# A hybrid decoder layer on eight cores: half of the merge gate moved between the key products

## The edit

The `ga` weights are put ahead of `q` in the order of the pieces. `og` is computed in steps 3 and 4 of the key stage, each half of it as one whole product, `ga` in steps 5 and 6, and `q` in step 7. ScalarE writes the sigmoids of `ga` to two staging tiles, from which SyncE stores them to device memory (0.25 MB each); they are loaded back into `gates` before the pieces of `gp`. The `gb` products take the places that the `ga` products had. The weight splits on both engines and the portions of taps are moved with them. The removal of `half_product`, which nothing calls any more, and the declarations of `ga_d` in device memory and of the semaphore `ga_stored` are left out below.

```diff
@@ -44,8 +44,8 @@
-PIECES = [(name, i, half) for name, i in [("k", 0), ("og", 0), ("og", 1), ("q", 0)] for half in range(2)]
-PIECES += [(name, i, half) for name in ("v", "ga", "gb") for i in range(2) for half in range(2)]
+PIECES = [(name, i, half) for name, i in [("k", 0), ("og", 0), ("og", 1), ("ga", 0), ("ga", 1), ("q", 0)] for half in range(2)]
+PIECES += [(name, i, half) for name in ("v", "gb") for i in range(2) for half in range(2)]
 PIECES += [(name, i, half) for name in ("gp", "cp") for i in range(2) for half in range(2)]
@@ -60,14 +60,14 @@
 USES[SLOT_CONV] = (PIECES.index(("cp", 0, 0)), len(PIECES), PIECES.index(("gp", 1, 1)))
-PIECE_SLOT = [0, 1, 2, 3, 2, 3, 2, 3, 2, 3, 0, 1]
+PIECE_SLOT = [0, 1] + [2, 3] * 6 + [0, 1]
 while len(PIECE_SLOT) < len(PIECES):
...
-USED = [PIECES.index(p) for p in (("og", 0, 0), ("og", 1, 0), ("q", 0, 0), ("k", 0, 0))]
+USED = [PIECES.index(p) for p in (("og", 0, 0), ("og", 1, 0), ("ga", 0, 0), ("ga", 1, 0), ("k", 0, 0), ("q", 0, 0))]
@@ -108,8 +108,9 @@
 BANK_USES = [(("T", 0, 0), 0), (("T", 0, 1), 1), (("T", 1, 0), 2), (("T", 1, 1), 3)]
-FILLS = ((("C", 0),), (("C", 1),), (("C", 2), ("C", 3)), (("og", 0),), (), (("og", 1),), (("q",), ("E", 1)), (("E", 2), ("E", 3)))
-FILL_BANK = {("C", 0): 2, ("C", 1): 7, ("C", 2): 2, ("C", 3): 7, ("og", 0): 7, ("og", 1): 2, ("q",): 7,
+FILLS = ((("C", 0),), (("C", 1),), (("C", 2), ("C", 3)), (("og", 0),), (("og", 1),), (("ga", 0),),
+         (("ga", 1), ("E", 1)), (("q",), ("E", 2), ("E", 3)))
+FILL_BANK = {("C", 0): 2, ("C", 1): 7, ("C", 2): 2, ("C", 3): 7, ("og", 0): 7, ("og", 1): 2, ("ga", 0): 7, ("ga", 1): 2, ("q",): 7,
              ("E", 1): 0, ("E", 2): 1, ("E", 3): 0}
@@ -123,8 +124,8 @@
 BANK_USES += [(("M", _d), _d % 4) for _d in (6, 7)] + [(("LV", 6), 6), (("LV", LEVELS), 7)]
-BANK_USES += [(("v", 0), 4), (("S", 0), 0), (("v", 1), 5), (("S", 1), 1), (("ga", 0), 2), (("O", 0), 6), (("O", 1), 7)]
-BANK_USES += [(("ga", 1), 4), (("mean",), 3), (("gb", 0), 0), (("var",), 5), (("oT", 0), 1), (("oT", 1), 2), (("gb", 1), 3), (("rs",), 5)]
+BANK_USES += [(("v", 0), 4), (("S", 0), 0), (("v", 1), 5), (("S", 1), 1), (("gb", 0), 2), (("O", 0), 6), (("O", 1), 7)]
+BANK_USES += [(("mean",), 3), (("gb", 1), 0), (("var",), 5), (("oT", 0), 1), (("oT", 1), 2), (("rs",), 5)]
 BANK_USES += [(("gp", 0), 6), (("gp", 1), 4), (("cp", 0), 7), (("cp", 1), 5), (("yT", 0), 0)]
@@ -367,6 +369,7 @@
         gate_w, bias_lo = at("gate_w", 192, [P, GATE], FR), at("bias_lo", 194, [P, GATE])
+        gate_stage = [at(f"gate_stage{i}", kb, [P, GATE]) for i, kb in enumerate((194, 32))]
         ones_f = at("ones_f", 110, [P, P])
@@ -735,8 +739,18 @@
             residual(7)
+            def store_gate(i):
+                sp.wait_ge(*evacuated("ga", i))
+                if i:
+                    sp.wait_ge(ga_stored, 16)
+                sp.dma_start(ga_d[i, :, :], gate_stage[i][:, :]).then_inc(ga_stored, 16)
             for p in range(2, piece("q", 0, 1) + 1):
+                if p == piece("q"):
+                    store_gate(0)
                 load_piece(p)
+            store_gate(1)
             for k in range(4, KT):
@@ -746,6 +760,10 @@
             for p in range(N_EARLY, len(PIECES)):
+                if p == piece("gp"):
+                    sp.wait_ge(ga_stored, 32)
+                    sp.dma_start(gates[:, 0:2, :], ga_d[:, :, :].rearrange("i p n -> p i n")).then_inc(ga_stored, 16)
                 if p == piece("gp"):
@@ -1081,15 +1084,15 @@
                     pe.wait_ge(operand_lo, lo_count("own"))
-                    half_product(("og", 0), 0)
+                    product_of(("og", 0), own)
                 elif n == 4:
-                    half_product(("og", 0), 1)
+                    product_of(("og", 1), own)
                 elif n == 5:
-                    half_product(("og", 1), 0), half_product(("og", 1), 1)
+                    product_of(("ga", 0), own)
                 elif n == 6:
-                    half_product(("q",), 0), decays(1)
+                    product_of(("ga", 1), own), decays(1)
                 else:
-                    half_product(("q",), 1), decays(3)
+                    product_of(("q",), own), decays(3)
@@ -1186,7 +1189,7 @@
-            product_of(("ga", 0), own)
+            product_of(("gb", 0), own)
@@ -1209,9 +1212,8 @@
-            product_of(("ga", 1), own)
             channel_mean("mean", conv, (conv_step, TAPS * KT))
-            product_of(("gb", 0), own)
+            product_of(("gb", 1), own)
@@ -1219,7 +1221,6 @@
             transposes(("oT",), on[:, :, :].rearrange("p h n -> p (h n)"), (0, 1), evacuated("O", 0), evacuated("O", 1))
-            product_of(("gb", 1), own)
@@ -1610,6 +1611,13 @@
+            def stage_gate(i):
+                act.wait_ge(*full("ga", i))
+                if i == 0:
+                    act.wait_ge(gate_step, 4)
+                read(A(gate_stage[i][:, :], bank("ga", i), ACT.Sigmoid), "ga", i)
             def conv_gate(k):
@@ -1666,25 +1674,28 @@
             ranks(4)
-            hi_upto(piece("og", 1, 0))
-            keys(4), soft(4), tile_hi(6)
-            out_gate(0)
+            hi_upto(piece("og", 1, 1))
+            keys(4), soft(4), tile_hi(6), out_gate(0)
             ranks(5)
-            hi_upto(piece("og", 1, 1))
-            keys(5), soft(5), tile_hi(7)
+            hi_upto(piece("ga", 0, 1))
+            keys(5), soft(5), tile_hi(7), out_gate(1)
             act.wait_ge(tri_in, 16)
...
             A(tri_r[:, :], tri[:, 0, :], ACT.Copy).then_inc(operand_hi, 1)
+            ranks(6), la_part(1), la_part(2), la_part(3)
+            hi_upto(piece("ga", 1, 1))
+            keys(6), soft(6), stage_gate(0)
+            ranks(7)
             hi_upto(piece("q", 0, 0))
-            out_gate(1)
-            ranks(6), la_part(1), la_part(2), keys(6), soft(6), la_part(3)
+            stage_gate(1)
             hi_upto(piece("q", 0, 1))
-            decayed_part(1)
-            ranks(7), after_part(3)
-            keys(7), soft(7), decayed_part(2), kd_part(1), logs(1)
+            act.wait_ge(ga_stored, 16)
+            after_part(3)
+            keys(7), soft(7)
+            decayed_part(1), decayed_part(2), logs(1), kd_part(1)
             act.wait_ge(*full("q"))
@@ -1696,6 +1707,7 @@
             conv_gate(4), conv_gate(5)
+            act.wait_ge(ga_stored, 32)
             act.wait_ge(*full("qT"))
@@ -1738,17 +1750,15 @@
                 read(A(v_sb[:, i, :], bank("v", i), ACT.Copy), "v", i)
-                hi_upto(through("ga", i))
+                hi_upto(through("gb", i))
                 act.wait_ge(*full("S", i))
...
-                name = (("ga", 0), ("ga", 1), ("gb", 0), ("gb", 1))[i]
-                act.wait_ge(*full(*name))
-                read(A(gates[:, i, :], bank(*name), ACT.Sigmoid), *name)
-            hi_upto(through("ga", 1))
+                act.wait_ge(*full("gb", i))
+                read(A(gates[:, 2 + i, :], bank("gb", i), ACT.Sigmoid), "gb", i)
             gate(0)
@@ -1756,19 +1766,15 @@
                   accum_out=stat[:, 16 + h:17 + h]).then_inc(late_sq, 1)
-            hi_upto(through("gb", 0))
-            gate(1)
-            hi_upto(through("gb", 1))
             act.wait_ge(centred, 1)
...
             hi_upto(through("gp", 0))
-            gate(2)
+            gate(1)
             for k in range(KT):
...
             hi_upto(through("gp", 1))
-            gate(3)
             for half in range(2):
@@ -2398,24 +2404,29 @@
             lo_upto(piece("og", 0, 0))
-            taps(56)
+            taps(54)
             lo_upto(piece("og", 0, 1))
-            tile_rest(5)
-            rank_rest(4), log_sum(0), taps(62)
+            tile_rest(5), taps(66)
+            rank_rest(4), log_sum(0)
             lo_upto(piece("og", 1, 0))
+            lo_upto(piece("og", 1, 1))
             tile_rest(6), taps(76)
-            rank_rest(5), after_sum(3), after_sum(4), taps(82)
-            lo_upto(piece("og", 1, 1))
-            tile_rest(7), taps(96)
+            rank_rest(5), taps(82)
+            lo_upto(piece("ga", 0, 0))
+            lo_upto(piece("ga", 0, 1))
+            tile_rest(7), after_sum(3), after_sum(4), taps(90)
+            rank_rest(6), la_rest(1), la_rest(2), la_rest(3)
+            lo_upto(piece("ga", 1, 0))
+            lo_upto(piece("ga", 1, 1))
+            taps(104)
+            rank_rest(7), taps(114)
             lo_upto(piece("q", 0, 0))
-            rank_rest(6), la_rest(1), la_rest(2), la_rest(3), taps(104)
             lo_upto(piece("q", 0, 1))
-            decay_keys(1)
-            rank_rest(7), after_rest(3), taps(112), kd_rest(1), taps(124), decay_keys(2), kd_rest(2), decay_keys(3)
+            after_rest(3), decay_keys(1), kd_rest(1), decay_keys(2), kd_rest(2), taps(124), decay_keys(3)
             log_sum(1)
@@ -2525,11 +2536,10 @@
             select(LEVELS)
-            lo_upto(through("ga", 0))
-            taps(210)
-            lo_upto(through("ga", 1))
+            taps(200)
```

(10 more changed lines are left out.)

## What the kernel has to compute

```python
# per layer: x += 1/2 post1(SwiGLU_1(pre1(x))); then the mixer; then the second FFN in the same form
q, k, v, g_lr, og, cu, gates = jnp.split(z, SPLIT_POINTS, axis=-1)      # z = h @ w_mix_in
...
o = gla_chunked(q, k, v, log_a)
o = rms_norm(o, gla_norm_g.astype(jnp.float32)).reshape(B, S, GLA_DV).astype(h.dtype)
y_gla = (o * jax.nn.silu(og)) @ gla_w_proj
...
u = causal_depthwise_conv(u, conv_dw_w, conv_dw_b)
u = jax.nn.silu(layer_norm(u, conv_ln_g, conv_ln_b))
y_conv = u @ conv_w_proj
gate_a, gate_b = jnp.split(jax.nn.sigmoid(gates), 2, axis=-1)
return (gate_a * y_gla + gate_b * y_conv) @ w_mix_out
```

## Baseline

| | before |
|---|---|
| time, median of 3 | 1054.51 us (1052.54 to 1095.17) |
| the profiled execution's own time | 1057.24 us |
| its span, slowest core | 1054.8 us |
| spans of the eight cores | 1040.4 to 1054.8 us |
| PE (TensorE matmul) busy | 1007.0 us, 95% |
| DVE (VectorE) busy | 773.1 us, 73% |
| ACT (ScalarE) busy | 500.1 us, 47% |
| mean granted clock of the slowest core | 0.991 |

### Profiler output for the unedited kernel

One profiled execution on the slowest core, in us unless ns is written; L12 is line 12 of the kernel. 1 busy time (PEld: TensorE's weight loads), 2 busy tenths in 40 slices (PEclk: granted clock), 3 DMA queues, 4 the chain that ended last, 5 costly groups with the idle time before them and its releaser, 6 DMA issues. The chain is left out here.

```text
span 1054.8 us, 12594 instructions; the slowest of 8 cores (1040.4 to 1054.8 us)
## 1 busy us (share of the span) xinstructions
PE 1007.0 (95%) x4592; PEld 822.4 (78%) x4592; DVE 773.1 (73%) x1076; ACT 500.1 (47%) x687; POOL 259.8 (25%) x203
## 2 busy tenths in 40 slices
PE   6999999999999999988999999999999999988897
PEld 2688888888888888867888777798798898766676
DVE  5998766666566475476676679657879989986776
ACT  4543333332332333233443377456588347865574
POOL 0607545544544544100000065200000004010000
PEclk9999999999999999999999999999999999989999
DMA  8313542533534342677468789612372069999994
GB/s 242 86 70 90 134 114 73 130 100 85 115 103 108 90 120 90 172 235 210 131 179 255 187 262 249 184 41 80 120 214 106 1 200 323 290 290 273 294 338 165
DMA packets 138604, 172.67 MB, mean 164 GB/s; under 512 B 6960, under 2 KB 91312, under 8 KB 137136
## 3 DMA queue, kind: packets, MB, share of 16 engines
q1 hardware_dynamic: 138544, 171.88, 56.7%
HBM read 151.15 MB, written 20.71 MB: 163 GB/s over the span
## 5 line engine op out<-in xcount | busy, mean ns | idle before, releaser
L2298 DVE TENSOR_TENSOR w_lo<-raw,w_hi 128x2048 fp32r<-128x2048 f32 (+1 forms) x64 | 142.6, 2253 | 15.4 <-ACT w_hi L1537 15.2
L2673 POOL TENSOR_TENSOR ws<-pw,ws 128x512 fp32r<-128x512 f32 x80 | 118.6, 1485 | 114.9 <-ACT ws L1365 84.9
L1537 ACT ACTIVATE w_hi<-raw 128x2048 fp32r<-128x2048 f32 (+1 forms) x64 | 119.6, 1889 | 55.9 <-DMA raw<-in_ffn_w_in 26.7
L2673 POOL TENSOR_TENSOR ws<-s_sum,ws 128x512 fp32r<-128x512 f32 x59 | 77.0, 1313 | 84.3 <-ACT ws L1365 84.3
L1522 ACT ACTIVATE f_h<-f_raw 128x1024 fp32r<-128x1024 f32 x55 | 58.2, 1059 | 79.9 <-DMA f_raw<-in_ffn_w_out 38.6
L1365 ACT ACTIVATE ws<-s_sum 128x512 fp32r<-128x512 f32 x60 | 36.6, 629 | 122.9 <-DVE s_sum L1885 72.1
L1365 ACT ACTIVATE ws<-pw 128x512 fp32r<-128x512 f32 x84 | 52.5, 628 | 79.3 <-PE PU L790 77.5
L2009 DVE TENSOR_TENSOR f_l<-f_raw,f_h 128x1024 fp32r<-128x1024 f32 x55 | 68.1, 1246 | 29.0 <-ACT f_h L1522 28.9
L1908 DVE TENSOR_TENSOR u<-PU,u 128x512 f32<-128x512 f32 x40 | 27.6, 691 | 73.1 <-PE PU L790 73.0
L889 PE MATMUL PU<-f_h 128*128 128x512 f32 x176 | 71.3, 405 | 8.7 <-DVE f_l L2009 8.7
L890 PE MATMUL PU<-f_l,f_h 128*128 128x512 f32 x176 | 70.5, 401 | 0.0
(11 more groups left out here) (442 smaller groups left out, 2800.4 us busy)
## 6 DMA issues: line engine op xcount, KB each, us to landing
raw<-in_ffn_w_in SPq DMA_DIRECT2D x44, 512.0 KB, 10.4
pw<-in_ffn_w_in SPq DMA_DIRECT2D x42, 512.0 KB, 8.9
raw<-in_w_mix_in SPq DMA_DIRECT2D x20, 1024.0 KB, 6.7
f_raw<-f_d SPq DMA_DIRECT2D x77, 256.0 KB, 3.8
f_raw<-in_ffn_w_out SPq DMA_DIRECT2D x66, 256.0 KB, 5.8
f_d<-s_buf SPq DMA_DIRECT2D x11, 1024.0 KB, 7.3
raw<-in_ffn_w_out SPq DMA_DIRECT2D x11, 1024.0 KB, 15.4
raw_c<-in_w_mix_in SPq DMA_DIRECT2D x16, 512.0 KB, 8.4
```

What stands on the lines that cost most here:

```text
L1537: A(w_hi[PIECE_SLOT[p]][:, c], raw[PIECE_SLOT[p]][:, c], ACT.Copy).then_inc(piece_hi, 1)
L2298: TT_(w_lo[s][:, c], raw[s][:, c], w_hi[s][:, c], ALU.subtract).then_inc(piece_lo, 1)
L2673: PT(ws[:, i, 1, :, :], form_source(name, par), ws[:, i, 0, :, :], ALU.subtract).then_inc(form_lo, 1)
```

## On the chip

New time over old: 1.0115, so slower.

The changed kernel takes 1069.31 us (median of 4, 1063.06 to 1084.24) against 1056.96 us for the kernel before with the runs of the same chip added. The ratio is 1.0115, 95% interval 1.0088 to 1.0142: slower by 12 us, with a resolution of about 3 us. In some executions the cores of one die show a lower granted clock and a longer time: the ratios leave these out, the medians do not, and where every execution on a chip shows it on the second die, as in the first three experiments, only cores 0 to 3 are compared.

The account below looks back on a forecast made before the run. TensorE was taken to bound the key stage, and weight loads to pace the last 150 us. With 4 us lost and 5 won, about 1 us faster, it predicted 1053 us, range 1045 to 1064.

Parts of the forecast that it names:

- the 11 us of gate products only move: Two gate products, 11.0 us together, are added to the key stage and taken from the stage after the state products.
- VectorE's relief of 9.2 us: Four weight splits of 2.29 us leave VectorE's full 880 to 900 us window for the key stage, mostly offsetting 11.0 us.
- The 5 us from the loads: Last 150 us: four 1 MB loads leave the queue, 13 us, of which about 5 us reach the end.
- The 4 us of new waits: Key stage: two ring slots serve a whole product per step, costing 1 us of TensorE wait in each of four steps.
- The store and reload of the sigmoids: Storing and reloading the gate's sigmoids, 0.5 MB each, takes under 2 us at 299 GB/s, off the path.
- The strongest way to the other side: Key-stage feeding fails, four steps wait 4 us each, later second FFN cancels the ring's gain: about 1067 us; no separate chance.

Follow-up runs that it names:

- first three experiments: Changed kernel without `ga`, with the second `gb` product behind the variance, and with added transposes, each separately, on one chip: 1079.92, 1090.97 and 1086.93 us.
- second profile: The changed kernel run again with nothing altered, on one chip with the version that moves the second `gb` product: ratio 1.0103 to the kernel before.

## Looking back

### Why the prediction was wrong

It forecast 1053 us (1045 to 1064), about 1 us faster; the kernel is 1.15% slower, 1069.31 us.

**The step that failed: that the 11 us of gate products only move.** The prediction added them to the key stage and took them from the stage after the state products, so that they stand in its sum as nothing; VectorE's relief of 9.2 us there was named as an offset on top, but has no term in the sum either. The first half is what happened: the eight key steps grew by 11.1 us. The second half did not: from the first `v` product to the second output projection (`cp`) the time fell by 1.3 us only (2.6 in a second profile). TensorE had been busy in that stage for nearly all of the time, but its work was not all that timed it. Close behind ran a chain of hand-overs: last convolution tap, mean, centring, square, variance, GpSimd's power, the diagonal, the low part of `oT`. The `ga` and `gb` products filled TensorE's gaps in it. With two of four fillings gone, and `gb` 1 ahead of the variance, waits of 1.3 us became 6.7, and no core escaped a half clock of 7 to 14 us there. Two measurements show that the order decides: with the second `gb` product put behind the variance the stage fell from 62.8 to 58.6 us on one chip and the ratio from 1.0103 to 1.0068; and leaving `ga` out of the kernel before, with nothing else moved, made that stage 7.4 us shorter. A third agrees but is weaker: the changed kernel with `ga` left out altogether was no faster than the kernel before (1048.9 against 1047.3 us on the cores 0 to 3) and its stage still took 63.8 us, but 7.3 us of its time were lost ahead of this stage, 4.7 of them in a wait for the weights of `q`.

**This is the main cause of the outcome:** the key stage pays 14.7 us, which is 11.1 us in its steps and 3.6 us behind them, and the stage that lost the work returns 1.3 us. What this stage kept of the 11 us has three parts. About 3.6 us (11.0 less 7.4) do not come back in the order of the kernel before either: there TensorE waits 3.7 us for the weights of `gb` 0, which ScalarE rounds late in its list. A further 4.2 us were lost to where the change left `gb` 1. The remaining 1.9 us (0.6 in the second profile) are mostly the clock: where it halved inside `gb` 1, the variance came 1.1 to 2.4 us later, on six cores of eight in the first profile and on two in the second.

**The clock.** The prediction had no term for it. TensorE was granted 1.00 throughout that stage before; after, on the slowest core, it dropped to 0.50 after TensorE had been busy for 2.97 of 5 us, and `gp` (the first output projection) took 13.44 instead of 11.12 us. With idle TensorE kept busy by transposes of no use, the half clock was gone on all cores, `gp` took 11.31 us, and the stage 2 to 3 us less in spite of the added work (measured on another chip than the changed kernel). The Trainium skill, in TensorE: Matmul & The Clock Gate, section What's actually happening, says that "the default state is throttled, and activity releases the throttle"; the run with the added transposes agrees.

**The 5 us from the loads.** The prediction let 5 of 13 us of load time reach the end, because 4 MB left the queue ahead of the second FFN. The second FFN's part of the span fell by 1.1 us, and by 0.4 us if the two cores of the kernel before that were granted a clock of 0.81 there are left out. Its first load was issued 25.0 us ahead of its first product, where it had been 26.7: no earlier, for it waits for ring slots, and those come free only as TensorE uses the weights in them. The loads ran dry in between (DMA share 0.12 from 908 to 913 us), with the issuing engine waiting up to 11.9 us for TensorE. With `ga` left out of the kernel before, 4 MB less as well, that part took as long as before on the cores without that level (113.4 us in both). The 1.8 us that came off between `cp` and the second FFN in the changed kernel, a part with no term in the sum, were not isolated.

**The 4 us of new waits.** The size was near, the place was not. On one core, waits for weight splits in the key steps went from 0.8 to 2.4 us, in five waits of 1.0 us or less. Behind the last key tile, where the prediction had nothing, 3.6 us were added: the decays of the first tiles come later in the lists of ScalarE and VectorE, and TensorE waits 1.5 us for the low part of the logarithms and 1.1 us for that of the past tokens (0.8 before). These two make 1.8 of the 3.6 us; the rest is spread over short gaps. This comes from the traces alone; no run took it away.

**The store and reload of the sigmoids** cost nothing, as forecast: each store landed in 2.3 us, the reload was issued 51 us before its first use and landed in 6.1 us, longer than the 2 us forecast, with no one waiting. The store's place in the queue probably did cost in one run: with `ga` left out, the load of `q` stood behind the first store, and TensorE waited 4.7 us for its weights in the key stage; no run moved that load.

**The strongest way to the other side** had 1067 us, close to the 1069.31, but by a mechanism that was not there: four waits of 4 us each for weights. The right number came from the wrong step.

### What to carry to other kernels

Work that fills the gaps of a chain is in part free where it stands (11.0 us of products cost 7.4 us here) and costs its full time in a stage that is full; before moving it, walk the chain that ends the stage, and count what TensorE will do in each gap afterwards. A stage in which two engines are both over 90% busy can still be set by the order in which they hand over to each other, so busy shares do not say what removing work returns: leaving the work out and moving nothing tells it. If fillings become scarce, keep them for the gap with the slowest hand-over, here the one of variance, power and diagonal.

### What the runs showed of the hardware

After gaps of 2.3 to 3.7 us between matmuls the granted clock fell to 0.50 in the changed kernel and in each of its variants but the one with added transposes, and in the kernel before with `ga` left out, on every core, but not after every such gap: core 0 of the changed kernel went through one of 2.67 us at 1.00 and fell after the next, of 2.33 us. In the kernel before, with waits of up to 1.1 us in the same stage, it stayed at 1.00. On the chip of the first three runs a third level appeared: a granted clock of 0.81, mostly in stretches of 4 to 16 us, with TensorE busy for all of the two windows shown here, from core 0 of the changed kernel with the second `gb` product moved:

```profile
905.00:910.00 5.00, 5.00 (x21) 4.16 (x20) 4.63 (x3) 5.00 (x4) 0.00 (x0) 0.81 1.04 369
910.00:915.00 5.00, 5.00 (x21) 4.15 (x20) 5.00 (x4) 4.34 (x3) 0.00 (x0) 0.81 0.94 216
```

It touched two cores of the profiled run of the kernel before as well, for 100 and 108 us of its last stage, and four of the kernel before with `ga` left out. The second FFN took 116.3 and 117.7 us on these two and 113.4 us (median) on the other six; the whole spans (1047.5 and 1054.3 us) hide it, as those of the others differ by more. The Trainium skill, same page, section Seeing it yourself, tells of such a level, 13/16, which it ascribes to a peak-current limiter; 0.81 agrees with the number, though the page speaks of the whole die and here cores 2 and 3 of the same die showed no 0.81 at all; no run here tests the cause.
